# Two score bank pairs, later group ends and moved weight splits in a two-layer hybrid encoder

## The diff under test

The mixer's group end, its two small ScalarE steps, the scaling and the turning back each move one step later. A turned group is written to the group's own output bank (4 or 5), and the first value product of the second group after it waits for the split of that group. Neighbourhood scores alternate between banks 0, 1 and 6, 7, and wait for the bias of items up to s - 3 rather than s - 1. The split of the cross output units 1 to 3 moves from before cross attention to its steps 3, 5 and 7. In a boundary the split of the third weight unit and the high and low parts of the third 128 tokens change places.

```diff
 # TensorE, attention
-                turn = 5 if part == "cross" else 6
+                turn = 5 if part == "cross" else 7
...
-                        else:
+                        elif s >= IT_C:
                             e.wait_ge(biased, L * ITEMS + s)
+                        elif s >= 4:
+                            e.wait_ge(biased, L * ITEMS + s - 2)
...
-                                e.matmul(bank[r][:, 0:256], at["qA"][rows[r], j, cut], ...
+                                e.matmul(near_scores(bank, s + r), at["qA"][rows[r], j, cut], ...
...
-                            e.matmul(bank[7][:], w[:, 0:P], w[:, 0:T], start=True, stop=True)
+                            e.matmul(bank[5][:], w[:, 0:P], w[:, 0:T], start=True, stop=True)
...
-                            e.wait_ge(o_read, L * GROUPS + (g - 1))
+                            if part == "mixer":
+                                e.wait_ge(o_split, L * 32 + splits_before(g - 1))
+                            else:
+                                e.wait_ge(o_read, L * GROUPS + (g - 1))
 # TensorE, turn_group
-                if g not in (0, 1, GR_X, GR_X + 1):
+                if g > GR_X + 1:
                     e.wait_ge(o_split, L * 32 + splits_before(g - 1))
 # ScalarE, boundary
+                high(e, u0 + 2)
                 u_high(b, 2)
-                high(e, u0 + 2)
 # ScalarE, attention (turn as above)
-                    s4 = s - 4
+                    s4 = s - 5
...
+                    if part == "cross" and s in (3, 5, 7):
+                        high(e, L * UNITS + U_XO + 1 + (s - 3) // 2)
 # ScalarE, before cross attention
-                    high(e, L * UNITS + U_XQ + j + RING)
+                    if j < 21:
+                        high(e, L * UNITS + U_XQ + j + RING)
 # VectorE, boundary
+                low(e, u0 + 2)
                 u_low(b, 2)
-                low(e, u0 + 2)
 # VectorE, attention (turn as above)
+                                S = near_scores(bank, t)
...
-                    s3 = s - 3
+                    s3 = s - (3 if part == "cross" else 4)
...
-                    s5 = s - 5
+                    s5 = s - 6
...
+                    if part == "cross" and s in (3, 5, 7):
+                        low(e, L * UNITS + U_XO + 1 + (s - 3) // 2)
 # VectorE, before cross attention
-                    low(e, u + RING)
+                    if j < 21:
+                        low(e, u + RING)
...
 def turned(bank, g):
-    return bank[4] if g in (GR_X - 1, GROUPS - 1) else bank[6 + g % 2]
+    if g < GR_X:
+        return bank[4 + g % 2]
+    return bank[4] if g == GROUPS - 1 else bank[6 + g % 2]
+
+def near_scores(bank, t):
+    return bank[t // 2 % 2 * 6 + t % 2][:, 0:256]
```

More of the change, by code:

```diff
@@ L476, in attention @@
                             for r in range(2):
-                                e.matmul(bank[r][:, 0:256], at["qA"][rows[r], j, cut], at["kA"][rows[r], j, keys],
+                                e.matmul(near_scores(bank, s + r), at["qA"][rows[r], j, cut], at["kA"][rows[r], j, keys],
                                          start=True, stop=True).then_inc(score_mm, 1)
```

## The computation

```python
for l in range(DEPTH):                                   # 2
    x = x + 0.5 * rms_norm(swiglu(rms_norm(x, ...), ffn_w_in[l, 0], ffn_w_out[l, 0]), ...)
    proj = rms_norm(x, ...) @ w_in[l]
    ya = neighbourhood_attn(qa * scale, ka, va, na_rpb[l])   # 6 heads of 64
    yb = hyena_mixer(...)                                    # 256 channels
    yc = dilated_mixer(qc * scale, kc, vc, t5_table)         # 6 heads of 64
    y = concat([rms_norm(ya, ...), rms_norm(yb, ...), rms_norm(yc, ...)])
    x = x + rms_norm(y @ w_out[l], ...)
    xa = memory_cross_attn(rms_norm(x, ...), rms_norm(mem, ...), xa_wq[l], xa_wkv[l], xa_wo[l])
    x = x + rms_norm(xa, ...)                                # 4 heads of 256
    x = x + 0.5 * rms_norm(swiglu(rms_norm(x, ...), ffn_w_in[l, 1], ffn_w_out[l, 1]), ...)
```

## The kernel as it stood

| | us |
|---|---|
| median of 3 runs | 2505.85 (2505.34 to 2508.46) |
| the profiled execution, own time | 2509.77 |
| its span | 2507.8 |
| TensorE matmul busy | 2457.3 (98%) |
| VectorE busy | 1021.5 (41%) |
| ScalarE busy | 928.7 (37%) |
| chain of waits: TensorE's share | 90% |

### Its profile

How to read it: one execution, slowest core, us unless ns; L and a number is a source line. 1 busy time by engine, 2 the same in 40 slices (tenths; PEclk the granted TensorE clock), 3 DMA queues, 4 the chain that set the end, 5 groups by cost and what they waited for, 6 DMA issues and landing times.

```text
span 2507.8 us, 47022 instructions
## 1 busy us (share of the span) xinstructions
PE 2457.3 (98%) x20196; PEld 2394.9 (95%) x20196; DVE 1021.5 (41%) x1335; ACT 928.7 (37%) x1509; POOL 115.0 (5%) x185
## 2 busy tenths in 40 slices
PE   8999999998999999999999999999989999999998
PEld 7999999997998999999999999999979989999998
DVE  4333227545364453332253332275354644332322
ACT  4333215226453353332253332252274444433312
POOL 0000000520000000000000000007000000000000
PEclk9999999999999999999999999999999999999999
DMA  4232323230134132323232323233302431323322
GB/s 160 88 100 84 101 93 126 77 133 21 68 110 144 34 111 91 100 84 102 84 113 90 100 85 101 83 126 85 137 1 68 136 117 51 110 87 97 97 96 76
DMA packets 66244, 236.39 MB, mean 94 GB/s; under 512 B 8882, under 2 KB 10632, under 8 KB 65600
## 3 DMA queue, kind: packets, MB, share of 16 engines
q1 hardware_dynamic: 57600, 209.74, 25.8%
q0 software_dynamic: 8224, 24.12, 3.1%
q10 hardware_dynamic: 288, 0.59, 0.1%
HBM read 232.29 MB, written 2.12 MB: 93 GB/s over the span
## 4 chain that ended last, share of the span: by engine, by line
PE 90%; DVE 4%; DMA 3%; ACT 2%; issue 1%; DVEq 0%; SPq 0%; ACTq 0%
PE bank L330 24%; PE bank L332 24%; PE bank L334 24%; PE bank L528 3%; DMA raw<-in_w_proj 2%; PE bank L384 2%; PE bank L385 2%; PE bank L386 2%; DVE wl L266 1%; PE bank L506 1%; PE bank L463 1%; PE bank L599 1%; ACT wh L261 1%; PE bank L484 1%; PE bank L371 1%
## 5 line engine op out<-in xcount | busy, mean ns | idle before, releaser
L266 DVE TENSOR_TENSOR wl<-raw,wh 128x1024 fp32r<-128x1024 f32 x392 | 483.4, 1233 | 441.5 <-ACT wh L261 439.9
L330 PE MATMUL bank<-uH,wh 128*128 128x256 f32 x3328 | 662.7, 280 | 0.0
L334 PE MATMUL bank<-uH,wl 128*128 128x256 f32 x3328 | 660.0, 279 | 0.0
L332 PE MATMUL bank<-uL,wh 128*128 128x256 f32 x3328 | 659.9, 279 | 0.0
L261 ACT ACTIVATE wh<-raw 128x1024 fp32r<-128x1024 f32 x392 | 413.2, 1054 | 613.3 <-PE bank L334 524.2
L330 PEld LDWEIGHTS bank<-uH,wh 128*128 128x128 f32 x3328 | 506.3, 188 | 2.4 <-issue 2.2
L332 PEld LDWEIGHTS bank<-uL,wh 128*128 128x128 f32 x3328 | 507.0, 188 | 0.0
L334 PEld LDWEIGHTS bank<-uH,wl 128*128 128x128 f32 x3328 | 506.9, 188 | 0.0
L1071 DVE TENSOR_TENSOR tmp<-bank,tmp 128x512 f32<-128x512 f32 x88 | 60.9, 692 | 625.7 <-PE bank L334 596.8
L330 PE MATMUL bank<-wh,hH 128*128 128x256 f32 x1408 | 281.6, 281 | 0.0
L332 PE MATMUL bank<-wl,hH 128*128 128x256 f32 x1408 | 281.1, 281 | 0.0
(11 more groups left out here) (200 smaller groups left out, 2740.8 us busy)
## 6 DMA issues: line engine op xcount, KB each, us to landing
raw<-in_w_first SPq DMA_DIRECT2D x176, 512.0 KB, 3.6
raw<-in_w_proj SPq DMA_DIRECT2D x128, 512.0 KB, 3.5
raw<-in_w_second SPq DMA_DIRECT2D x88, 512.0 KB, 3.5
gain_rows<-in_grow POOLq DMA_DIRECT2D x15, 512.0 KB, 5.2
strip<-bias_of_distance POOLq DMA_DIRECT2D x2, 2688.0 KB, 12.1
strip<-in_rpb POOLq DMA_DIRECT2D x96, 24.0 KB, 2.2
xs<-in_x SPq DMA_DIRECT2D x4, 512.0 KB, 8.5
fwd<-in_k_fwd POOLq DMA_DIRECT2D x4, 512.0 KB, 5.2
```

Of the source, the lines that this page charges most:

```text
L266: e.tensor_tensor(wl[u % RING][:], raw[u % RAWS][:], wh[u % RING][:].bitcast(F32), ALU.subtract).then_inc(split_ready, 1)
L330: e.matmul(b[:, c], still_h, hi[:, c], start=first and c.start == 0, stop=False)
L332: e.matmul(b[:, c], still_h, lo[:, c], start=False, stop=False)
L334: mm = e.matmul(b[:, c], still_l, hi[:, c], start=False, stop=last and c.stop == n)
```

## Measured

Run time went down by 1.3%.

The changed kernel took 2475.53 us (median of 4 runs, 2474.94 to 2478.04) against 2507.15 us for the kernel before beside it: ratio 0.9872, 95% interval 0.9861 to 0.9884, 31.6 us faster.

The account below looks back on a forecast made before the run. The prediction took TensorE, busy 98% of the span, to bound the kernel, so only its idle stretches could be won. Its terms 8 + 2 + 4 + 3 = 17 us took 2505.85 to 2489 us, range 2481 to 2497.

Parts of the forecast that it names:

- Direction, and TensorE as the bound: Whole kernel: TensorE, busy 98% of the span, bounds it and only idle stretches can be won; faster by over 0.2% given 0.89.
- The neighbourhood half: Mixer: two bank pairs should remove the 9.7 us score wait; 4 of 6.5 us idle a layer counted, 8 us for two.
- The dilated half: Mixer: TensorE idles 1.8 us of 41.80; group ends after odd items should free about 1 us a layer, 2 us.
- Cross attention: Without the 1.23 us split before the maxima, exponentials come about 1.4 us sooner and half-speed matmuls shrink; 4 us in all.
- Boundaries: Seven waits for a weight split, 4.9 us, 3 counted; the later low half of the activations just meets its reader.
- The way to the other side: Mixer: late group end makes value products wait for splits, about 1 us in each of 14 groups; 2512 us; slower 0.03.
- the four terms: Predicted savings: neighbourhood half 8, dilated half 2, cross attention 4, boundaries 3 us; sum 17 us.

## Looking back

### Why the kernel became faster by 31.6 us, and why the prediction fell short

The main cause is the order of the work on VectorE in the mixer. A group's end (its division by the sums and its norm, once in six items) stood between the two bias additions of a score pair, and TensorE waits for such a pair as a whole; the change moved it behind the pair. With the group end put back one step, and all else kept, the kernel took 2489.99 us instead of 2475.53, and in the traces 12.6 us of the difference lie in the mixer. With it moved one step further, which puts it inside a pair again, the kernel took 2492.23 us, 13.6 us of the difference in the mixer. Of the 32.3 us that the traces show saved, the mixer holds 17.0. TensorE's idle time in the mixer attention of the first layer fell from 8.3 to 0.4 us.

Point by point:

- **Direction, and TensorE as the bound: right.** The prediction looked for the gain in TensorE's idle stretches, and in the slow matmuls behind one of them. TensorE's idle time in the span went from 50.5 to 25.0 us (span less busy time), 25.5 of the 33.9 us by which the profiled spans differ. The other 8.4 us are busy time that shrank with the same count of matmuls, 3.7 of them in cross attention. The Trainium skill, "Perfetto Trace Analysis", section "Identifying the Most-Contended Engine", calls matmul busy share a poor measure of the distance to the limit; the trace agrees, for part of the gain came out of the 98% in which TensorE counted as busy.
- **The neighbourhood half: the wait was read rightly, its remedy only in part, and the size was too small.** The prediction said that a group end between two biases makes the wait of the next scores long, but credited the second pair of score banks, with its looser wait, with removing it. With the old wait put back on the changed kernel the traces differ by 1.1 us and the medians by 2.3: once the group end stands behind the pair, the biases are done almost in time. With the group end put back instead, banks and looser wait brought this half only from 40.4 to 38.3 us, not to 34.7. The two remedies overlap. The prediction also counted only 4 of 6.5 us of idle time a layer (5.0 of them in this half, the rest already dilated work), because transposes wait for exponentials and ScalarE is "not far behind". As idle time of the matmuls that wait came only with the group end put back, 1.3 us in all. After the change ScalarE was busy 25.09 of 34.70 us and held nothing up: 0.24 us of idle time is left, and the half gave 11.5 us in two layers, not 8.
- **The dilated half: right cause, mis-sized term.** The prediction counted 1.8 us of idle time a layer and 1 us of gain. Its window began 9 us after the first dilated score; from that score on the idle time was 3.2 us a layer, which is also what the named wait of 6.5 us in two layers gives. All but 0.13 us was won, and the half gave 5.5 us instead of 2.
- **Cross attention: the right split, half its price.** The prediction held that the split of a weight unit that VectorE does ahead of the first maxima costs 1.4 us and a little clock a layer, 4 us in all. With that one split moved alone the kernel took 2476.32 us, 0.8 us short of the full change, so the place was right. Its price, from the traces, was 8.0 us: 3.7 us of TensorE's stop, where 2.8 were counted, and 4.3 us of matmul time behind the stop, where about 1.2 were counted. Before, the granted clock of the two stages was 0.92 and 0.96; with the split moved it was 1.00.
- **Boundaries: right cause, mis-sized term.** The prediction counted 3 of 4.9 us of waits for a weight split, because the low half of the activations, which now comes later, would just meet its reader. It was not waited for: with the old order put back the traces are 6.4 us apart (the medians 7.6), and the block of products behind a boundary takes 23.8 instead of 24.8 us. Before the change the matmuls of that block waited up to 0.7 us for the split, their weight loads 0.9, and the block lost 1.0.
- **The way to the other side did not come.** The prediction's worry was that value products wait for the splits of the bank that they now share with a turned group, about 1 us in each of 14 groups. No such wait stands among TensorE's waits after the change; with the group end one step later still it appears, at 0.9 us in all.

The step of the prediction that failed is the sizing of the four terms, 17 us where the traces show 32.3. In the neighbourhood half and at the boundaries it counted only a part of the wait, 4 us a layer and 3 us in all, expecting that another step would then be late; after the change none was, and 5.7 us a layer and 6.5 us in all were won. In the dilated half it took the idle time from a window that began too late, 1.8 us instead of 3.2, and counted 1 of it. In cross attention it undersized the slow matmuls behind the stop, about 1.2 us instead of 4.3. In the mixer a cause was wrong as well: in the neighbourhood half the moved group end, not the banks, did most of it.

### What to carry to other kernels

Where one engine serves a pair that another waits for whole, look at what stands between the two in its instruction stream: a task of about 1.7 us (634.37 to 636.11 in the trace before) was nearly free here behind the pair. Inside it, it cost 12.6 us over the two mixers, and moved a step too far 13.6. Try the order before buying slack with buffers. When a wait is to be removed, cut the window at the stage's own first and last instruction, and ask what the engine that would be next waits for itself. Its busy share does not settle it: ScalarE was busy 72% and 78% of the two halves after the change and held nothing up, and 68% of the neighbourhood half with the group end put back, where TensorE did wait for it.

### What the runs showed of the hardware

Here a long stop of TensorE cost its clock, and a shorter one did not. In the changed kernel with the three splits put back the third cross score started at 794.78 us behind a stop of 5.07 us. In the window that begins 2.2 us after that start (length, busy by engine, granted clock) the clock is at the half level, 1.2 GHz, and in the next, with TensorE busy throughout, it is on its way back:

```profile
797.00:799.00 2.00, 2.00 (x8) 1.53 (x7) 0.42 (x1) 0.84 (x3) 0.00 (x0) 0.50 0.00 0
799.00:801.00 2.00, 2.00 (x9) 1.76 (x9) 0.42 (x1) 0.84 (x3) 0.00 (x0) 0.81 0.00 0
```

The four score matmuls right behind the stop took 2.07 us. With only the last of the three splits moved the stop was 2.50 us, the same four took 1.13 us, and the granted clock of the stage stayed at 1.00. The Trainium skill, "TensorE: Matmul & The Clock Gate", Part 1, says that the slow clock is the resting state and that activity lifts it; these rows agree.

Identical code did not always run at one pitch. In the first feed-forward stage ScalarE's 22 casts, paced by the same matmuls, spread over 231.8 us in the trace of the kernel before:

```profile
L796 ACT ACTIVATE hH<-tmp x22: 614/635/636, 40.2 to 272.0; 128x512 f32 x22
```

and over 229.6 us in that of the changed kernel:

```profile
L801 ACT ACTIVATE hH<-tmp x22: 615/638/638, 41.0 to 270.6; 128x512 f32 x22
```

The changed kernel with the group end put back showed 231.8 us in this stage again; with the group end one step later still this stage took 229.6 us and the last feed-forward stage 231.8 instead of 229.6. So the 2.2 us are not the change's. Since the first cast came 0.8 us later after the change, 1.4 us of them remain, most of what the ledger of 32.3 us leaves of the 33.9 us between the two spans. A difference between two medians can hold such a step, which no edit explains. Why was not tested.
